# Hybrid trunk kernel: gates' columns ahead of RG's second gate half, gate weights' last splits in two groups, RG's gate turned in another bank

**Trace summary.** The page is one execution under the profiler, slowest core; times in us unless marked ns, Lnnn a source line. Parts: engine busy times, 40 slices in busy tenths (PEclk is TensorE's granted clock), DMA queues, the critical chain, the costliest instruction groups (busy, mean ns, idle before and its releaser), DMA issues. The chain is left out here.

```text
span 364.4 us, 4838 instructions; the slowest of 8 cores (361.1 to 364.4 us)
## 1 busy us (share of the span) xinstructions
PE 354.1 (97%) x1761; PEld 274.9 (75%) x1761; DVE 205.0 (56%) x383; ACT 202.9 (56%) x359; POOL 91.6 (25%) x91
## 2 busy tenths in 40 slices
PE   7999999989999999999899999999999999999995
PEld 3888887558767777877678888888888866767884
DVE  2734454655987944961462013442125779877875
ACT  3647673469459758678621013322417588767774
POOL 0000085930000172000008300366384000313420
PEclk9999999999999999999999999999999999999999
DMA  7999974321110232100700003532241994255951
GB/s 170 333 287 288 322 242 114 115 59 29 29 59 29 58 88 65 51 3 23 206 3 1 0 2 127 174 94 75 86 131 31 274 308 168 88 201 147 262 170 58
DMA packets 24390, 45.29 MB, mean 124 GB/s; under 512 B 2864, under 2 KB 3760, under 8 KB 24368
## 3 DMA queue, kind: packets, MB, share of 16 engines
q1 hardware_dynamic: 23664, 44.30, 40.8%
q10 hardware_dynamic: 704, 0.69, 0.5%
HBM read 44.39 MB, written 0.52 MB: 123 GB/s over the span
## 5 line engine op out<-in xcount | busy, mean ns | idle before, releaser
L503 PE MATMUL pA<-main_h,xh 128*128 128x512 f32 x188 | 77.3, 411 | 1.4 <-DVE main_l L1332 1.4
L505 PE MATMUL pA<-main_h,xl 128*128 128x512 f32 x188 | 73.7, 392 | 0.0
L504 PE MATMUL pA<-main_l,xh 128*128 128x512 f32 x188 | 73.4, 390 | 0.0
L489 POOL CAST own_h<-own_raw 128x512 fp32r<-128x512 f32 x40 | 27.7, 694 | 179.8 <-DMA own_raw<-in_w_own 127.3
L1332 DVE TENSOR_TENSOR main_l<-main_raw,main_h 128x512 fp32r<-128x512 f32 x82 | 54.5, 704 | 18.6 <-ACT main_h L965 18.3
L491 POOL TENSOR_TENSOR own_l<-own_raw,own_h 128x512 fp32r<-128x512 f32 x40 | 54.6, 1365 | 3.2
L965 ACT ACTIVATE main_h<-main_raw 128x512 fp32r<-128x512 f32 x82 | 47.0, 622 | 10.4 <-DMA main_raw<-in_w_all 10.3
L503 PEld LDWEIGHTS pA<-main_h,xh 128*128 128x128 f32 x188 | 35.3, 188 | 11.3 <-DVE main_l L1332 3.0
L505 PEld LDWEIGHTS pA<-main_h,xl 128*128 128x128 f32 x188 | 35.3, 188 | 7.8
L504 PEld LDWEIGHTS pA<-main_l,xh 128*128 128x128 f32 x188 | 35.4, 188 | 5.9
L503 PE MATMUL pA<-xh,main_h 128*128 128x512 f32 x64 | 26.4, 413 | 0.0
(11 more groups left out here) (357 smaller groups left out, 712.4 us busy)
## 6 DMA issues: line engine op xcount, KB each, us to landing
main_raw<-in_w_all SPq DMA_DIRECT2D x40, 256.0 KB, 6.5
own_raw<-in_w_own SPq DMA_DIRECT2D x36, 256.0 KB, 2.6
main_raw<-in_w_out SPq DMA_DIRECT2D x24, 256.0 KB, 4.2
xraw<-in_xT SPq DMA_DIRECT2D x16, 256.0 KB, 7.7
xn<-in_x SPq DMA_DIRECT2D x8, 512.0 KB, 8.6
main_raw<-in_w_own SPq DMA_DIRECT2D x12, 256.0 KB, 4.5
late_raw<-in_w_gate SPq DMA_DIRECT2D x10, 256.0 KB, 6.2
main_raw<-in_w_gate SPq DMA_DIRECT2D x6, 256.0 KB, 9.7
```

What stands on the lines that cost most here:

```text
L489: g.tensor_copy(own_h[i][:, :], own_raw[i][:, :]).then_inc(s_oh, 1)
L503: mm(bank, st_h, mv_h, start=first, stop=False)
L504: mm(bank, st_h, mv_l, start=False, stop=False)
L505: return mm(bank, st_l, mv_h, start=False, stop=last)
```

**Starting point.**

| | us |
|---|---|
| time, median of 2 | 365.78 (365.19 to 366.37) |
| the profiled execution's own time | 366.35 |
| its span on the slowest core | 364.4 (cores: 361.1 to 364.4) |
| PE busy | 354.1 (97%) |
| DVE busy | 205.0 (56%) |
| ACT busy | 202.9 (56%) |
| POOL busy | 91.6 (25%) |

**Reference program.**

```python
u = rmsnorm(h, norm_g[l])
z = jnp.einsum('bsd,de->bse', u, w_in[l])
(rg_x, rg_gate, fq, fk, fv, ff, f_gate,
 mq, mk, mv, mi, mf, mo, m_gate) = jnp.split(z, splits, axis=-1)
y_rg = rglru(rg_x, ...) * jax.nn.silu(rg_gate)
y_fox = forgetting_attention(fq, fk, fv, ff, ...) * jax.nn.silu(f_gate)
y_ml = mlstm(mq, mk, mv, mi, mf, mo, ...) * jax.nn.silu(m_gate)
y = jnp.concatenate([y_rg, y_fox, y_ml], axis=-1)
h = h + jnp.einsum('bse,ed->bsd', y, w_out[l])
gate = jax.nn.sigmoid(jnp.einsum('bsd,de->bse', rmsnorm(h, ple_norm_g[l]), w_ple_gate[l]))
h = h + gate * jnp.einsum('bsp,pd->bsd', p[l], w_ple[l])
```

**Modification.** The matmuls of the gates' columns move from step 22 of phase 1 to step 20, ahead of RG's second gate half at 21. The eight loads of `late` weights, issued in a row before, are put between the ring's loads in BESIDE, each waiting only for the scores of the head pair whose keys its buffer takes. Their copies and splits, and those of the ring's last six pieces, are grouped anew around hT. RG's gate is turned in bank pO, one step later, instead of pA0; the waits of the output projection and of the first attention product follow.

```diff
--- before.py
+++ after.py
@@ -94,7 +94,8 @@
 GATE_T_AT = (22, 31)
 
 EARLY_AT = {14: 0, 24: 1}
-LATE_AT = {33: (2,), 34: (3,), 35: (4, 5)}
+LATE_AT = {31: (2, 3), 34: (4, 5)}
+LATE_LOAD_AT = {16: (2,), 18: (6,), 20: (3,), 22: (7,), 24: (4,), 25: (8,), 26: (5,), 27: (9,)}
 
 
 C_NG, C_PG, C_CW, C_CB, C_BA, C_BXA, C_BXB, C_LAM, C_TINY, C_EPS, C_VP = 0, 8, 16, 32, 36, 40, 44, 48, 52, 53, 54
@@ -164,8 +165,7 @@
     order += [("late", n) for n in range(EARLY)]
     for i, (kind, n) in enumerate(BESIDE):
         order.append(("main", N_MAIN + n + RING) if kind == "tail" else ("own", n + OWN_RING))
-        if kind == "tail" and n + RING == N_TAIL - 1:
-            order += [("late", n) for n in range(EARLY, N_LATE)]
+        order += [("late", n) for n in LATE_LOAD_AT.get(i, ())]
     order += [("main", N_MAIN + n + RING) for n in range(N_TAIL, len(TAIL))]
     return [(kind, n) for kind, n in order if n < {"main": N_MAIN + len(TAIL), "own": len(OWN_STEPS), "late": N_LATE, "row": 1}[kind]]
 
@@ -434,7 +434,7 @@
                                          row[32 * e:32 * e + 32, :].bitcast(F32)).then_inc(l_row, 16)
                 else:
 
-                    sp.wait_ge(*((s_mu, 5 * NB - 1) if n < EARLY else (s_sc, FOX_H)))
+                    sp.wait_ge(*((s_mu, 5 * NB - 1) if n < EARLY else (s_sc, 2 * ((n - EARLY) % 4) + 2)))
                     sp.dma_start(late_raw[n][:, :], source((kind, n))).then_inc(l_late[n], 16)
 
 
@@ -565,7 +565,7 @@
                 else:
                     if a == 8:
 
-                        pe.wait_ge(*((s_yr, 1), (s_ot, 7))[b])
+                        pe.wait_ge(s_ot, (5, 7)[b])
                     pe.wait_ge(s_yl, 1 if a >= 8 else 2 if a < 4 else 3 if a < 6 else 4)
                     last = step(pA[b][:, :], yh[a // 4][:, a % 4, :], yl[a // 4][:, a % 4, :], hi[:, :], lo[:, :], a == 8, a == 7)
                     if a == 7:
@@ -752,7 +752,7 @@
                 pe.wait_ge(s_p1, 2 * p + 2)
                 if p == 0:
                     pe.wait_ge(s_vs, NB)
-                    pe.wait_ge(s_og, 1)
+                    pe.wait_ge(s_yr, 1)
                 if p == 2:
 
                     pe.wait_ge(s_fo, 3)
@@ -818,7 +818,7 @@
             def rg_gate_transposes():
                 pe.wait_ge(s_og, 3)
                 for i in range(4):
-                    last = tp(pA0[:, i * P:(i + 1) * P], mg_t[:, i * P:(i + 1) * P], ident)
+                    last = tp(pO[:, i * P:(i + 1) * P], mg_t[:, i * P:(i + 1) * P], ident)
                 last.then_inc(s_rgt, 1)
 
             def fox_gate_transposes(r):
@@ -847,8 +847,8 @@
                 3: [lambda: rstd_rows()],
                 16: [lambda: gate_rows()],
                 18: [lambda: rg_gates(0, 0)],
+                20: [lambda: gate_columns()],
                 21: [lambda: rg_gates(0, 1)],
-                22: [lambda: gate_columns()],
                 34: [lambda: gate_sums()],
                 45: [lambda: rg_gates(1, 0)],
                 48: [lambda: gate_maxima()],
@@ -890,7 +890,7 @@
             phase(4, range(NB), extra)
 
 
-            extra = {6: [lambda: ml_y_transposes()], 5: [lambda: k_transposes(NB - 1)], 14: [lambda: rg_gate_transposes()]}
+            extra = {6: [lambda: ml_y_transposes()], 5: [lambda: k_transposes(NB - 1)], 15: [lambda: rg_gate_transposes()]}
             for p in range(FOX_H // 2):
                 a, b = 2 * p, 2 * p + 1
                 extra.setdefault(PT0_AT[a], []).append(lambda h=a: probs_transposes(h, 0))
@@ -1285,22 +1285,24 @@
             nc.scalar.preload_act_table_set("natural_log_exp_and_others")
             late_hi(6, 7)
             for n, k in enumerate(H_ORDER):
+                if n == 1:
+                    late_hi(8)
                 act.wait_ge(s_ht, n % 2 + 1)
                 if n > 1:
                     act.wait_ge(s_hl, n - 1)
-                if n == 4:
-                    late_hi(8, 9)
                 if n == 6:
+                    late_hi(9)
+                    main_hi(*range(T_GATE, T_GATE + 3))
                     act.wait_ge(s_h, 2)
                     af(th[:, :], ht[:, :], ACT.Square, accum_out=fin[:, 0:1]).then_inc(s_hq, 1)
                 af(hT_h[:, k, :], (pT, pC)[k // 4][:, (k % 4) * P:(k % 4 + 1) * P], ACT.Identity,
                    scale=prm[:, C_PG + k:C_PG + k + 1]).then_inc(s_hh, 1)
-            main_hi(*range(T_GATE, T_GATE + N_GATE))
             act.wait_ge(s_hq, 1)
             act.wait_ge(s_hr, 1)
             af(fin[:, 2:3], fin[:, 1:2], ACT.Ln).then_inc(s_hs, 1)
             act.wait_ge(s_hs, 1)
             af(fin[:, 3:4], fin[:, 2:3], ACT.Exp, scale=-0.5).then_inc(s_hs, 1)
+            main_hi(*range(T_GATE + 3, T_GATE + N_GATE))
             act.wait_ge(s_hs, 2)
             nc.scalar.preload_act_table_set("exp_and_others")
             for i, (cs, _) in enumerate(END):
@@ -1729,10 +1731,10 @@
                         probs_out(h)
                 if i == 8:
                     y_low(0, yl[2][:, :, :], pT[:, :], yh[2][:, :, :])
-                if i == 14:
+                if i == 15:
                     y_flat = y_rg[:, :, :].rearrange("p c t -> p (c t)")
                     dve.wait_ge(s_rgt, 1)
-                    stt(y_flat, y_flat, 0.5, pA0[:, :], ALU.mult, ALU.mult).then_inc(s_yr, 1)
+                    stt(y_flat, y_flat, 0.5, pO[:, :], ALU.mult, ALU.mult).then_inc(s_yr, 1)
                 if i == 19:
                     dve.wait_ge(s_ot, 7)
                     stt(fox_g[:, :], fox_o[:, :], 1.0, fox_g[:, :], ALU.add, ALU.mult).then_inc(s_og, 1)
@@ -1760,14 +1762,17 @@
                 if n == 2:
                     late_lo(5)
                 if n == 4:
-                    late_lo(7, 9)
+                    late_lo(7)
+                if n == 6:
+                    late_lo(9)
+                    main_lo(*range(T_GATE, T_GATE + 3))
                 if n == 7:
                     dve.wait_ge(s_hq, 1)
                     v.tensor_scalar(fin[:, 1:2], fin[:, 0:1], 4.0 / D, 4.0 * EPS, ALU.mult, ALU.add).then_inc(s_hr, 1)
                 dve.wait_ge(s_hh, n + 1)
                 stt(hT_l[:, k, :], (pT, pC)[k // 4][:, (k % 4) * P:(k % 4 + 1) * P], prm[:, C_PG + k:C_PG + k + 1],
                     hT_h[:, k, :], ALU.mult, ALU.subtract).then_inc(s_hl, 1)
-            main_lo(*range(T_GATE, T_GATE + N_GATE))
+            main_lo(*range(T_GATE + 3, T_GATE + N_GATE))
             dve.wait_ge(s_pl, 2)
             for i, (cs, in_bank) in enumerate(END):
                 dve.wait_ge(s_th, i + 1)
```

**Predicted.** TensorE, busy for 97% of the span, was taken to bound the kernel. The terms 1.36 + 0.15 + 0.3 gave 1.8 us off, from 365.78 to 364.0 us; range 362.9 to 365.3 us.

**Effect.** Change in run time: +0.57%.

| | before | after |
|---|---|---|
| time, median | 365.74 us (10 runs) | 367.72 us (11 runs) |
| ratio | | 1.0057, 95% interval 1.0042 to 1.0072 |
| profiled execution: time, slowest span | 366.35, 364.4 | 367.42, 365.5 |

The change costs 2.0 us.

A forecast was written before the change was run, and what follows sets the result against it.

The forecast's parts named there:

- All three terms of the prediction's sum: Gates' columns 1.36 us, turned RG gate 0.15 us, earlier table load at the end 0.3 us: 1.8 us off together.
- The loads and splits of the gate weights: From 345 us on, earlier ones give gapless TensorE nothing; they count only where ScalarE sets the end, about 0.3 us.
- the way to the other side: Attention stage: a delayed w_out piece or step 31's copies cause one wait of about 2.5 us; kernel ends at 366.5 us.
- The gates' columns: Ahead of RG's second gate half, their matmuls fill TensorE's hole and leave nothing behind: 1.36 us off.
- a wait at 181 us: TensorE's 1.27 us wait for main_l at 180.99 us should move along with TensorE's own steps, not eat the gain.
- The transposes of RG's gate: They wait 0.20 us; turned one step later, that wait goes: 0.1 to 0.2 us off.
- Two more copies of gate weights at step 31: They might hold up ScalarE before a split TensorE needs; one such wait of about 2.5 us more than eats the gain.
- The table load: ScalarE's load at 357.02 us, after six copies of main_h and before the first tanh, comes about 0.3 us earlier.
- a copy at 0.58 us: Each ScalarE copy was priced at 0.58 us, from which the table load's gain of about 0.3 us was taken.
- The square: ScalarE's square at 351.89 us comes some 0.6 us later, as one late and three main copies fill idle time before it.

**Why the prediction was wrong.**

The prediction was 364.0 us, 1.8 below before; measured were 367.72 us, 2.0 above. Main cause: four 256 KB loads of gate weights, issued between the last loads of the output projection's weight (w_out), make those land late. With only these four moved the kernel took 0.58% more than before (interval 0.26 to 0.91%), with all eight moved and nothing else 0.69% and 0.63%; the whole change took 0.57% more (0.42 to 0.72%). All three terms of the prediction's sum (1.36, 0.15 and 0.3 us off) are judged below, and the first two have the wrong sign.

1. The loads and splits of the gate weights were given no cost, because TensorE runs without a gap from 345 us on and so gains nothing from having them earlier. This step failed, and on the slowest cores it is the largest miss. It looked at when the gate weights are needed and not at what the DMA engines carry meanwhile. In the kernel before the last w_out piece is issued at 335.0 us and its product starts at 344.06: 9 us in which it has to land, be copied by ScalarE and be split by VectorE. Median time from issue to landing of the last six w_out loads, from each kernel's slowest core, before, after, and with only the last four loads moved:

```profile
main_raw<-in_w_out SPq DMA_DIRECT2D x6, 256.0 KB, 3.8
```

```profile
main_raw<-in_w_out SPq DMA_DIRECT2D x6, 256.0 KB, 8.5
```

```profile
main_raw<-in_w_out SPq DMA_DIRECT2D x6, 256.0 KB, 9.1
```

ScalarE then idles for the piece (4.1 us in three waits after; no such wait before), VectorE splits it late, and TensorE stands. From the last attention product to the last w_out matmul it takes 7.29 us on every core before, and 7.67 to 9.72 after. With the eight loads put back behind w_out and the first four late copies put back to their steps, all else of the change kept, it is 7.25 to 7.29 us again. The prediction did name this as the way to the other side (a delayed w_out piece, 366.5 us), but gave it no weight in the sum and put the range's top at 365.3. The Trainium skill's "DMA: Bandwidth & Descriptors", section "Issuing engines are not separate DMA queues", says that DMAs started by ScalarE, SyncE or GpSimd all run on the same 16 DMA engines and interleave. Here SyncE issues all of them, and the trace agrees as far as it goes: 3.8 us to landing turned into 8.5 for the same bytes once others lie between. Only some cores lose time, others each time, because the slack is fixed and the landing is not: with all eight loads moved alone, the last piece took 5.9 to 10.2 us to land on the eight cores (2.6 to 4.5 before), and only the cores above 7 us had a longer stretch. Why the landing differs so much between cores is not settled.

2. The gates' columns were put ahead of RG's second gate half, to fill a hole of 1.36 us in TensorE's work: 1.36 us off in the sum. Failed: 0.38 us on. The wait in front of that half is at the head of a chain that runs on through ScalarE (tanh, exponentials, logs) and VectorE (scan, then zx, which takes the next input columns out of their bank), and TensorE needs that zx 17 us later. Before, zx began at 95.78 us and TensorE's next step at 96.52, without a named wait: the slack was nil. TensorE's 1.36 us saved at 79.5 became 1.67 us of waiting at 96.6. And as the columns take 1.7 us and the hole only 1.36, the half itself started later, which pushed the chain. With the columns alone moved, the stretch from the first to the third gate product took 26.48 us against 26.10. The prediction had checked a wait at 181 us for whether it would eat the gain, one that only a single core of before has, and not the first place where VectorE hands back to TensorE. On the mean core this is the largest miss, 1.7 us between forecast and measured.

3. The transposes of RG's gate were moved one step later, to save their wait: 0.1 to 0.2 us off in the forecast. Failed in the same way: 0.4 us on. The transposes had filled a hole before the second head's exponentials; without them TensorE waits 0.9 us there, and the transposes then cost their own time one step later, where there is no hole. With this part alone the scores of the second to the third head pair lie 10.81 us apart against 10.40 (middle core), and the first to the second pair's as far as before.

4. Two more copies of gate weights at step 31 of the attention stage were named as a danger, since they could hold up ScalarE before a split that TensorE needs. The copies do cost 0.4 us in the w_out stretch, but not by ScalarE's time. They release a GpSimd split that then runs beside VectorE's three splits of w_out pieces, and these take 4.05 us together instead of 2.96. In a kernel with the copies at step 31 and only the first four loads moved, the four that leave the w_out stretch as it was, all eight cores showed it (7.67 to 7.72 us instead of 7.29). The Trainium skill's "SBUF — State Buffer", section "Who interferes with whom", says that a VectorE instruction with two SBUF inputs contends with a GpSimd instruction that reads SBUF; the trace agrees: VectorE's split takes 0.68 us alone and up to 1.77 beside GpSimd's.

5. The table load was to come 0.3 us earlier by the new grouping. Measured against the last matmul it does on the mean core (2.96 us ahead of it instead of 2.62), but that mean hides two kinds of cores: three had it 0.5 to 0.9 us earlier, the other five, with the slowest among them, 0.1. So the size agrees in part by luck, and the slowest core, which sets the time, gained next to nothing. The forecast priced a copy at 0.58 us; the six in a row took 3.23, or 0.54 each. The square was to come 0.6 us later; on those five cores it came 1.1 later, behind three more copies.

On the mean core the sum is 0.38 for the columns, 0.45 for the turned gate's stretch, 1.07 for w_out (0.4 of it the copies'), and 0.46 given back behind it (0.13 up to the last gate matmul, 0.33 at the end): 1.4 us. On the core with the longest way from RG's first gate product to the end the loads weigh most: 2.4 us in the w_out stretch, the copies' share included. The medians of the times differ by 2.0. In the times alone only the loads are to be seen; the columns alone gave a ratio of 0.999 and the turned gate alone 0.9997, each with an interval of 0.3% either way, and their 0.4 us are known from the traces.

**What to carry to other kernels.**

A wait that vanishes from the busiest engine is a gain only if no other chain comes back to that engine later without slack: follow the releaser of the wait to its next hand-over, and look at the idle time there, named or not (here 17 us later, nil). Work that fills a hole is free where it is and costs its full time anywhere else. Before loads are moved forward, list the loads that are needed in that very stretch and their time from issue to need, and ask how much later they may land. Here four loads between the last w_out pieces took that slack on some cores, and four others, issued 17 to 29 us before the last attention product, did not. Look at all cores: the slowest one sets the time, and a mean can hide it.

**What the runs showed of the hardware.**

- 256 KB loads that land 3.1 to 4.8 us after their issue (median of the last six w_out pieces, by core) took 5.3 to 9.8 us with eight loads of the same size moved ahead, four of them between these six. The damage in time is uneven: with the same kernel one core lost nothing (7.28 us from the last attention product to the last w_out matmul) and another 2.9 us (10.14), and which ones changed between the two profiled executions.
- VectorE's subtraction of 128x512 float32 takes 0.68 us alone and up to 1.77 us beside a GpSimd subtraction of the same shape, which itself took 1.64 to 1.73 instead of 1.28 us there. No VectorE subtraction with GpSimd idle took over 0.70 us. An engine off the critical path, released earlier, slowed one that was on it.
